# A routed SwiGLU on one core: tokens and results of an expert item by rows through DRAM, hidden units in groups of 1024, weight stream shifted by half an item

**Trace summary.** The page is one execution under the profiler, slowest core; times in us unless marked ns, Lnnn a source line. Parts: engine busy times, 40 slices in busy tenths (PEclk is TensorE's granted clock), DMA queues, the critical chain, the costliest instruction groups (busy, mean ns, idle before and its releaser), DMA issues.

```text
span 1492.9 us, 21166 instructions
## 1 busy us (share of the span) xinstructions
PE 1435.6 (96%) x7337; PEld 1203.0 (81%) x7337; DVE 1214.9 (81%) x1296; ACT 957.5 (64%) x1066; POOL 116.3 (8%) x90
## 2 busy tenths in 40 slices
PE   6898999999997999999999999999999999999996
PEld 6776999989775788788888878878888887887884
DVE  6977444467887998898799899889879989988997
ACT  5234433434344777877778777787777877768774
POOL 1542000002451000000000000000000000000000
PEclk9889999999797999999999999999999999999998
DMA  9623655545325999899899989979979999998992
GB/s 310 228 93 106 201 177 194 187 152 174 108 92 192 322 379 367 308 377 376 306 366 379 334 307 379 380 265 378 377 276 368 373 354 317 388 373 294 379 382 87
DMA packets 201187, 425.64 MB, mean 285 GB/s; under 512 B 7846, under 2 KB 49466, under 8 KB 201146
## 3 DMA queue, kind: packets, MB, share of 16 engines
q1 hardware_dynamic: 199594, 420.64, 78.8%
q10 hardware_dynamic: 1296, 4.33, 0.9%
q0 software_dynamic: 256, 0.13, 0.0%
HBM read 424.02 MB, written 1.05 MB: 285 GB/s over the span
## 4 chain that ended last, share of the span: by engine, by line
PE 90%; DVE 6%; POOL 2%; ACT 1%; issue 1%; DMA 1%; POOLq 0%; DVEq 0%; SPq 0%
PE bank L1182 27%; PE bank L1184 27%; PE bank L1183 27%; PE bank L1418 2%; PE bank L1465 2%; PE bank L1455 2%; DVE work L841 1%; PE bank L1234 1%; POOL work L505 1%; DVE w_lo L777 1%; DVE stats L812 1%; DMA raw<-in_w_in_dram 1%; DVE xs L824 0%; DVE xs L818 0%; POOL work L508 0%
## 5 line engine op out<-in xcount | busy, mean ns | idle before, releaser
L788 DVE TENSOR_TENSOR w_lo<-raw,w_hi 128x1024 fp32r<-128x1024 f32 x676 | 783.5, 1223 | 45.6 <-ACT w_hi L586 45.1
L586 ACT ACTIVATE w_hi<-raw 128x1024 fp32r<-128x1024 f32 x678 | 682.3, 1060 | 82.4 <-PE bank L1184 80.2
L1182 PE MATMUL bank<-w_hi,a_hi 128*128 128x512 f32 (+1 forms) x992 | 392.5, 396 | 0.2 <-DVE a_lo L804 0.2
L1184 PE MATMUL bank<-w_hi,a_lo 128*128 128x512 f32 (+1 forms) x992 | 383.7, 387 | 0.0
L1183 PE MATMUL bank<-w_lo,a_hi 128*128 128x512 f32 (+1 forms) x992 | 383.2, 386 | 0.0
L1182 PEld LDWEIGHTS bank<-w_hi,a_hi 128*128 128x128 f32 x992 | 186.8, 188 | 38.1 <-issue 1.9
L1183 PEld LDWEIGHTS bank<-w_lo,a_hi 128*128 128x128 f32 x992 | 186.9, 188 | 37.9 <-issue 1.9
L1184 PEld LDWEIGHTS bank<-w_hi,a_lo 128*128 128x128 f32 x992 | 186.5, 188 | 38.4
L1182 PE MATMUL bank<-w_hi,h_hi 128*128 128x512 f32 x536 | 210.3, 392 | 0.0
L1184 PE MATMUL bank<-w_hi,h_lo 128*128 128x512 f32 x536 | 208.8, 390 | 0.0
L1183 PE MATMUL bank<-w_lo,h_hi 128*128 128x512 f32 x536 | 208.7, 389 | 0.0
(11 more groups left out here) (188 smaller groups left out, 1033.9 us busy)
## 6 DMA issues: line engine op xcount, KB each, us to landing
raw<-in_moe_wg_dram SPq DMA_DIRECT2D x114, 1024.0 KB, 6.9
raw<-in_moe_wu_dram SPq DMA_DIRECT2D x113, 1024.0 KB, 7.2
raw<-in_moe_wd_dram SPq DMA_DIRECT2D x109, 1024.0 KB, 6.8
raw<-in_w_in_dram SPq DMA_DIRECT2D x18, 1024.0 KB, 6.1
raw<-in_ffn_wg_dram SPq DMA_DIRECT2D x11, 1024.0 KB, 5.2
raw<-in_ffn_wu_dram SPq DMA_DIRECT2D x11, 1024.0 KB, 5.4
raw<-in_ffn_wd_dram SPq DMA_DIRECT2D x11, 1024.0 KB, 4.9
raw<-in_w_o_dram SPq DMA_DIRECT2D x8, 1024.0 KB, 8.5
```

The source lines that it names most:

```text
L586: nc.scalar.activation(w_hi[:, n % SPLIT_SLOTS, part], raw[:, n % RAW_SLOTS, part], ACT.Copy).then_inc(w_hi_ready, 1)
L788: nc.vector.tensor_tensor(w_lo[:, slot, part], raw[:, n % RAW_SLOTS, part], w_hi[:, slot, part].bitcast(F32), ALU.subtract).then_inc(w_lo_ ...
L1182: nc.tensor.matmul(target, s_hi, m_hi, start=first, stop=False)
L1184: return nc.tensor.matmul(target, s_lo, m_hi, start=False, stop=last)
```

**Old kernel.**

| | us |
|---|---|
| time, median of 3 runs (1496.04 to 1497.59) | 1496.2 |
| span of the profiled execution | 1492.9 |
| TensorE matmul busy (share) | 1435.6 (96%) |
| VectorE busy | 1214.9 (81%) |
| ScalarE busy | 957.5 (64%) |
| GpSimd busy | 116.3 (8%) |
| HBM read over the span | 424.02 MB, 285 GB/s |

**Computes.**

```python
def moe_swiglu(x, w_router, wg, wu, wd):        # N_EXPERTS 8, TOP_K 2, D_FF_EXPERT 3584, 256 tokens
    b, s, d = x.shape
    xt = x.reshape(b * s, d)
    logits = (xt @ w_router).astype(jnp.float32)
    top_v, top_i = lax.top_k(logits, TOP_K)
    top_w = jax.nn.softmax(top_v, axis=-1)
    gates = jnp.sum(jax.nn.one_hot(top_i, N_EXPERTS, dtype=jnp.float32) * top_w[..., None], axis=1)
    out = jnp.zeros_like(xt)
    for e in range(N_EXPERTS):
        out = out + gates[:, e:e + 1].astype(x.dtype) * swiglu(xt, wg[e], wu[e], wd[e])
    return out.reshape(b, s, d)
```

**Change tried.** Tokens of items 1 and on are no longer gathered by matmul: the rows of x are stored in DRAM, a token list per item is built once with tiny bf16 matmuls, and GpSimd's indirect DMA fetches the item's rows, which TensorE transposes. An item's result is stored to DRAM instead of being scattered; at the end GpSimd fetches two rows per token by indirect DMA, scales and adds them, and only the last item is still combined by matmul. The hidden units go in groups of 1024, 1024, 1024 and 512 with two PSUM banks for each of gate, up, down and transposes. The loop body begins in the middle of group 1's gate units, with the next item's group 0 inside it; the last item has its own shorter code. GpSimd takes the low part of six half units of an item. The spare units are gone.

```diff
+GROUPS = [(0, 1024), (1024, 1024), (2048, 1024), (3072, 512)]
...
+HEAD = 2
+OWN = (group_units("g", 1, HEAD) + group_units("u", 1) + group_units("d", 0)
+       + group_units("g", 2) + group_units("u", 2) + group_units("d", 1)
+       + group_units("g", 3) + group_units("u", 3) + group_units("d", 2))
+AHEAD0 = group_units("g", 0) + group_units("u", 0)
+TAIL = group_units("d", 3)
+AHEAD1 = group_units("g", 1, 0, HEAD)
+LEAD = AHEAD0 + AHEAD1
+BODY = OWN + AHEAD0 + TAIL + AHEAD1
+LAST = OWN + TAIL
...
+BY_POOL = {("u", 1, 2), ("d", 0, 2), ("u", 2, 2), ("d", 1, 2), ("u", 3, 1), ("d", 2, 2)}
...
+        x_rows = nc.dram_tensor("x_rows", (SEQ + MAX_ITEMS, D), F32).ap()
+        y_store = nc.dram_tensor("y_store", (MAX_ITEMS + 1, P, D), F32).ap()
...
+            kind, g, u = unit
             if kind == "d":
-                m = moe_wd[0, bass.ds(e, 1)].rearrange("a (k p) n -> p (a k) n", p=P)
-                k0 = ch * (CW // P) + 2 * part_
-                return m[:, k0:k0 + 2, :]
+                k0 = GROUPS[g][0] // P + 2 * u
+                return moe_wd[0].rearrange("e (k p) n -> p (e k) n", p=P)[:, bass.ds(e * (FE // P) + k0, 2), :]
             m = moe_wg if kind == "g" else moe_wu
             m = m[0, bass.ds(e, 1)].rearrange("a (k p) n -> p (a k) n", p=P)
-            return m[:, 4 * part_:4 * part_ + 4, ch * CW:(ch + 1) * CW]
+            at, width = GROUPS[g]
+            k = UNIT // width
+            return m[:, k * u:k * u + k, at:at + width]
...
+            def store_y(item):
+                block_ = sp.snap(item)
+                sp.wait_ge(my_ready, item + 1)
+                sp.dma_start(y_store[bass.ds(block_, 1)].rearrange("a p n -> p (a n)"), y_sb).then_inc(y_stored, 16)
+            def load_body(item, own, following):
+                for i, unit in enumerate(BODY):
+                    e = own if i < len(OWN) or unit in TAIL else following
+                    slot_free(BODY, i, item)
+                    load(unit, e, MOE_UNIT + len(LEAD) + i)
+                    if i == 14:
+                        store_y(item)
...
+            def gather_rows(ap, source, to, limit, done):
+                nc.gpsimd.indirect_dma_start(to, None, source, bass.IndirectOffsetOnAxis(ap=ap, axis=0),
+                                             bounds_check=limit).then_inc(done, 16)
...
+                pool.wait_ge(x_ready, XQ * 3)
+                for t in range(TT):
+                    pool.dma_start(x_rows[t * P:(t + 1) * P, :], xs[:, t, :]).then_inc(x_stored, 16)
+                step(nc.gpsimd.memset(xg, 0.0))
+                pool.dma_start(x_rows[SEQ:SEQ + MAX_ITEMS, :], xg[0:MAX_ITEMS, :]).then_inc(x_stored, 16)
+                for i in range(NE, MAX_ITEMS + 1):
+                    pool.dma_start(y_store[i], xg).then_inc(x_stored, 16)
...
+                for j in range(1, MAX_ITEMS):
+                    for t in range(TT):
+                        ins = nc.gpsimd.tensor_scalar(hot_b[:, j - 1, t, :], c("iota"), slot_of[:, t, j:j + 1], None, ALU.is_equal)
+                ins.then_inc(hot_b_ready, 1)
...
+                with pool.Fori(0, last) as item:
+                    pool.wait_ge(item_psum, item + 1)
+                    nc.gpsimd.tensor_copy(cur_idx[:], tok_idx[:, bass.ds(item, 1)]).then_inc(idx_set, 1)
+                    pool.wait_ge(idx_set, item + 1)
+                    gather_rows(cur_idx[:, 0:1], x_rows[:, :], xg, item + SEQ, xg_loaded)
+                    for part, (_, unit, s) in enumerate(parts_of(BODY)):
+                        if by_pool(BODY, unit, s):
+                            lo_by_pool(BODY, part, item)
+                for part, (_, unit, s) in enumerate(parts_of(LAST)):
+                    if by_pool(LAST, unit, s):
+                        lo_by_pool(LAST, part, last)
+                    if part == end_of(LAST, "u", 2):
+                        pool.wait_ge(picks_ready, 2)
+                        pool.wait_ge(y_stored, last * 16 + 32)
+                        for t in range(TT):
+                            for j in range(2):
+                                gather_rows(row_idx[:, t, j:j + 1], y_store.rearrange("i p n -> (i p) n"), y_rows[:, t, j, :], last + (MAX_ITEMS * P), rows_gathered)
+                pool.wait_ge(rows_gathered, 16 * 2 * TT)
+                for t in range(TT):
+                    for j in range(2):
+                        step(nc.gpsimd.tensor_scalar(y_rows[:, t, j, :], y_rows[:, t, j, :], row_gate[:, t, j:j + 1], None, ALU.mult))
+                        total = nc.gpsimd.tensor_tensor(acc[:, t, :], acc[:, t, :], y_rows[:, t, j, :], ALU.add)
+                        if j == 0:
+                            step(total)
+                    total.then_inc(acc_ready, 1)
...
-                    pool.wait_ge(spare_loaded, 16 * len(SPARE_ITEMS))
-                    slot = (MOE_UNIT + SPARE_POS) % RAW_SLOTS
-                    for j, item in enumerate(SPARE_ITEMS):
-                        pool.wait_ge(w_lo_ready, LO_BASE + PARTS * (item * NU + SPARE_POS + 1 - RAW_SLOTS))
-                        nc.gpsimd.tensor_copy(raw[:, slot, :], spare[:, j, :]).then_inc(raw_loaded[slot], 16)
...
+            def multiply(units, part, base, at, item, target, stationary, first, final):
+                i, unit, s = parts_of(units)[part]
+                wait_lo_part(pe, units, part, at, item)
+                m_hi, m_lo = split_pair(base + i, unit_k(unit))
+                kind, g, u = unit
+                if kind == "d":
+                    rows_ = [(2 * u + s, s)]
+                else:
+                    own = unit_k(unit) // PARTS
+                    rows_ = [(unit_k(unit) * u + own * s + r, own * s + r) for r in range(own)]
+                width = D if kind == "d" else GROUPS[g][1]
+                s_hi, s_lo = stationary
+                for k, row in rows_:
+                    for h in range(width // 512):
+                        half = slice(512 * h, 512 * h + 512)
+                        ins = product(target[:, half], (s_hi[:, k, :], s_lo[:, k, :]), (m_hi[:, row, half], m_lo[:, row, half]),
+                                      first and (k, row) == rows_[0], final and (k, row) == rows_[-1])
+                ins.then_inc(w_used, 1)
...
+            def own_groups(units, item):
+                here = MOE_UNIT + len(LEAD)
+                for g in (1, 2, 3):
+                    if g > 1:
+                        pe.wait_ge(mg_act, item * NG + g)
+                    gate_up(units, "g", g, here, LEAD_PARTS, item)
+                    if g == 1:
+                        pe.wait_ge(item_lo, item + 1)
+                    elif g == 3 and units is LAST:
+                        pe.wait_ge(gT_ready, 1)
+                    else:
+                        pe.wait_ge(mh_lo, item * NG + g - 1)
+                    transpose_h(g - 1, item)
+                    gate_up(units, "u", g, here, LEAD_PARTS, item)
+                    pe.wait_ge(mh_lo, item * NG + g)
+                    if g == 1:
+                        pe.wait_ge(my_ready, item + 1)
+                    if g == 3:
+                        break
+                    down_parts(units, g - 1, item, slice(0, 8))
...
+            pe.wait_ge(item_lo, 1)
+            gate_up(LEAD, "g", 0, MOE_UNIT, 0, 0)
+            pe.wait_ge(routed, 1)
+            gate_up(LEAD, "u", 0, MOE_UNIT, 0, 0)
+            pe.wait_ge(hot_b_ready, 1)
+            for j in range(1, MAX_ITEMS):
+                for t in range(TT):
+                    ins_ = nc.tensor.matmul(t_pair[:, j:j + 1], hot_b[:, j - 1, t, :], tokens_b[:, t:t + 1], start=(t == 0), stop=(t == TT - 1))
+            ins_.then_inc(idx_psum, 1)
+            pe.wait_ge(mg_act, 1)
+            gate_up(LEAD, "g", 1, MOE_UNIT, 0, 0)
...
+            with pe.Fori(0, last) as item:
+                own_groups(BODY, item)
+                pe.wait_ge(xg_loaded, item * 16 + 16)
                 for k in range(KT):
-                    for t in range(TT):
-                        last = nc.tensor.matmul(bank[1 + 2 * (k // 4)][:, (k % 4) * P:(k % 4 + 1) * P], xs[:, t, k * P:(k + 1) * P],
-                                                one_hot[:, t, :], start=(t == 0), stop=(t == TT - 1))
-                    if k % 4 == 3:
-                        last.then_inc(gather_psum, 1)
...
-            combine(items)
+                    ins_ = nc.tensor.transpose(t_pair[:, k * P:(k + 1) * P], xg[:, k * P:(k + 1) * P], ident)
+                ins_.then_inc(item_psum, 1)
...
+                down_parts(BODY, 2, item, slice(0, 8))
+                here = MOE_UNIT + len(LEAD)
+                pe.wait_ge(mg_act, item * NG + 4)
+                pe.wait_ge(item_lo, item + 2)
+                gate_up(BODY, "g", 0, here, LEAD_PARTS, item)
+                transpose_h(3, item)
+                gate_up(BODY, "u", 0, here, LEAD_PARTS, item)
+                pe.wait_ge(mh_lo, item * NG + 4)
+                down_parts(BODY, 3, item, slice(0, 4))
```

(185 more changed lines are left out.)

393 lines of the change are left out of this document (188 added, 205 removed).

**Predicted.** TensorE, never idle in the expert stage, was taken as the bound: net 48 us less gives 1448 us, and a little over half of a 14 us DMA penalty makes 1456 us, range 1444 to 1482.

**Outcome.** Faster: a run takes 2.8% less time than it did.

The kernel now takes 1453.4 us against 1496.1 us in the same comparison: ratio 0.972 (95% interval 0.971 to 0.973), 42.7 us less. The profiled executions went from 1492.9 to 1449.0 us.

The account below looks back on a forecast made before the run.

Parts of the forecast that it names:

- Main cause: Expert stage: TensorE never stands idle and bounds the kernel; an item takes 123.5 us, of which 114.3 us are products.
- The step that was too simple: Expert stage: nine gathers and nine combines become one each, 52 us counted as less time on TensorE.
- The step that failed: Expert loop's DMA stream: 45.1 MB an item at 378 GB/s takes 119.3 us, 14 us more in all, a little over half added.
- The 378 GB/s I took for the DMA engines' best: Weight stream: the rate the DMA engines moved in their best stage; an item would ask for 384 GB/s.
- the longer pieces of the gate and up rows: Weight loads: wider groups give longer pieces of these rows, which may help the DMA engines; no size given.
- Mis-sized term: Expert loop: TensorE's time for one item, put at 123.5 us before the change and 117.5 us after.
- The saving on TensorE in the expert stage: Expert stage: fewer gathers, combines and gate transposes, less the added row transposes, give net 48 us less on TensorE.
- VectorE "has room": Expert loop: VectorE hands six parts of 1.2 us to GpSimd and so does not become the limit.
- The other side: Expert loop: extra traffic and row-wise transfers hold the stream to 347 GB/s, 130 us an item, about 1540 us; slower: chance 0.09.

**Why the prediction was right, and where its steps were off.**

The forecast was 1456 us in a range of 1444 to 1482, and 1453.4 us came.

- **Main cause.** TensorE paces the expert loop, and the change takes 6.6 us an item off it (124.92 to 118.34 us): gather (3.49 us) and combine (3.03 us) go, 0.79 us of transposes come, and 0.9 us of slow starts of products go. Putting the gather's matmuls back beside the new path made the kernel 24.5 us slower, 3.5 us a round, so this time counts in full. Seven rounds at 6.58 us, 46.1 us, are more than the whole gain of 42.7 us.
- **The step that was too simple: what TensorE no longer executes was taken straight off the time.** In the old order it does not come off. Cutting gather and combine alone to a quarter of their matmul work took the kernel from 1495.7 to 1482.1 us, 13.6 us, where what was cut was worth 4.9 us an item (6.5 us down to the 1.6 us that the rest took with no wait behind it), 39 us in all. TensorE then waited, in each item, 0.6 us for the last hidden block and 1.1 us for a low part queued behind the hidden block's multiply, steps that gather and combine had covered, and 0.2 us further on; smaller delays make up the rest of the 2.9 us an item that came back. With these two steps moved behind other products as well it took 1457.2 us, 38.4 us less; the move alone gave 1495.9 us, nothing. So in the old kernel the gain needs both: less work on TensorE, and an order in which nothing stands bare where that work was. The changed kernel has such an order (transposes and multiplies of a group stand behind several units of another), and its loop has no wait of TensorE; that the order keeps it free of waits is read from the trace, and no run took the order away. I had not looked for this condition, and the sum came out because the change meets it.
- **The step that failed: a cost of the DMA engines.** 45.1 MB an item at 378 GB/s were to cost 14 us in all, and a little over half of that, 8 us, was added. It cost nothing. In stretches of 100 us from 500 to 1400 us the stream ran at 377 to 385 GB/s, ScalarE waited for no load in the loop, and with a third of the matmuls left out the stream rose to 410 GB/s, where ScalarE did wait for loads, 122 us in 850. The 378 GB/s I took for the DMA engines' best were not their best even in the kernel before, which has 388 GB/s from 900 to 920 us, and 20 us of the changed kernel reach 413. The rate was what TensorE asked for: a unit of 1.05 MB in every four products of 0.68 us is 385 GB/s. The Trainium skill, "DMA: Bandwidth & Descriptors", section "Where 436 GB/s comes from", puts the ceiling of a core's ports at 435 GB/s, and no stretch given here exceeds it. Whether the longer pieces of the gate and up rows help the stream stays open: the old kernel with the same third left out reached 395 GB/s, with VectorE 98% busy.
- **What was missing in its place.** Two waits of 1.8 and 3.3 us in the last item, and about 3 us at the loop's start: the first product began 1.3 us later (477.5 against 476.3 us) and from 478 to 483 us the granted clock was 0.62 to 0.71, 1.8 us lost. Together they are 8 us, as much as I had put down for the DMA engines. That the two agree is luck, and so is part of the closeness of the total.
- **Mis-sized term.** An item before was put at 123.5 us and is 124.9, one after at 117.5 and is 118.3, so an item saves 6.6 us and not 6.0: products just behind transposes, gather or combine start more slowly, 1.45 us an item before and 0.56 us after. The change cuts these places from nine to five an item. The saving on TensorE in the expert stage, put at 48 us, was 51.9 (52.6 less 0.7 for the small bf16 matmuls); 51.9 - 8.1 = 43.8 us are the 43.9 us between the two profiled executions.
- **VectorE and GpSimd.** That VectorE "has room" held: with all subtractions on VectorE the changed kernel takes 1454.7 us. The share given to GpSimd is no part of the gain.
- **The other side**, the row-wise transfers holding the stream at 347 GB/s and the kernel at 1540 us, did not come near: the stream ran at 381 GB/s from 600 to 1200 us.

**What to carry to other kernels.**

Before counting an instruction of the pacing engine as gain, look what other engines finish while it runs: in the old kernel a 3 us combine hid a multiply and a subtraction, and cutting gather and combine gave 14 of 39 us until those steps were moved. A move that is worth nothing alone (1495.9 us) can be worth 25 us together with a cut, so test them together. And a transfer rate beside a busy engine is first that engine's demand; it is a limit only where an engine waits for loads (in the changed kernel none did at 381 GB/s; with a third of the matmuls left out ScalarE did, at 410).

**What the runs showed of the hardware.**

VectorE's subtraction is held up by one of GpSimd's until that ends. In the changed kernel, from 600 to 1200 us, 355 of VectorE's float32 subtractions of 128x1024, with both inputs in SBUF, ran clear of GpSimd's subtractions and took 1.22 us each. Every one that began while a GpSimd subtraction ran, 45 in the whole trace, ended 1.08 to 1.09 us after GpSimd's, whenever it had begun. The longest took 3.43 us:

```profile
677.62 3.43 DVE L972 TENSOR_TENSOR w_lo<-raw,w_hi 128x1024 fp32r<-128x1024 f32 x1
```

```profile
677.56 2.41 POOL L620 TENSOR_TENSOR w_lo<-raw,w_hi 128x1024 fp32r<-128x1024 f32 x1 [8.39 <-ACT w_hi L749]
```

The averages of 1305 ns with six of GpSimd's an item beside it, and of 2.0 us beside GpSimd's scaling and adding, are mixtures of such. VectorE's subtraction with an input in PSUM took 1.21 us where it began beside GpSimd's scaling. The Trainium skill, "GPSIMD Engine Reference", section "1. Specifications", says that the SBUF interfaces are shared with VectorE and that instructions with two SBUF inputs contend; the rows here agree.

In the old kernel with gather and combine cut, whose loop uses Copy and Silu on ScalarE, one Silu ahead of the loop took the loop's table loads away (16 of 1.28 us), and that gave no measurable time.
